# Sixty-four key steps moved behind the first two mixer products, and the result stores moved up

**Profiler page.** The page is one execution under the profiler, slowest core; times in us unless marked ns, Lnnn a source line. Parts: engine busy times, 40 slices in busy tenths (PEclk is TensorE's granted clock), DMA queues, the critical chain, the costliest instruction groups (busy, mean ns, idle before and its releaser), DMA issues.

```text
span 707.0 us, 15035 instructions
## 1 busy us (share of the span) xinstructions
PE 667.5 (94%) x5678; PEld 335.2 (47%) x5678; DVE 323.5 (46%) x808; ACT 182.1 (26%) x383; POOL 260.7 (37%) x398
## 2 busy tenths in 40 slices
PE   6999998998979989998999998999999999999995
PEld 3544655864757556777454554333333333333321
DVE  1492595268698758886121266114102400530025
ACT  3300402467647654443021121001100100110100
POOL 2356255468577675881000005304300610200051
PEclk9999999999989999999999988999999999999999
DMA  8977536158820799998891068999999999999975
GB/s 286 245 202 215 146 117 127 31 185 227 234 59 3 206 301 331 321 276 235 340 420 42 31 267 282 335 415 378 419 408 417 420 421 407 419 426 409 409 257 211
DMA packets 91374, 192.34 MB, mean 272 GB/s; under 512 B 17138, under 2 KB 59538, under 8 KB 85021
## 3 DMA queue, kind: packets, MB, share of 16 engines
q1 hardware_dynamic: 73029, 149.05, 59.5%
q0 software_dynamic: 13408, 34.18, 14.8%
q10 hardware_dynamic: 4864, 8.13, 3.1%
HBM read 174.63 MB, written 17.25 MB: 271 GB/s over the span
## 4 chain that ended last, share of the span: by engine, by line
PE 57%; DVE 6%; issue 1%; ACT 1%; DMA 0%; DVEq 0%; ACTq 0%
PE bank L1610 33%; PE bank L1492 8%; PE bank L1433 2%; DVE xh L2749 1%; PE bank L1515 1%; PE bank L1525 1%; PE bank L1336 1%; PE bank L1648 1%; PE bank L1482 1%; PE bank L1369 1%; PE bank L1339 1%; PE bank L1281 1%; DVE arena L2466 1%; PE bank L1506 1%; PE bank L1328 1%
## 5 line engine op out<-in xcount | busy, mean ns | idle before, releaser
L1610 PE MATMUL bank<-arena,proj 128*32 128x512 f32 x1728 | 236.9, 593 | 2.2 <-DVE proj L2697 1.4
L1610 PEld LDWEIGHTS bank<-arena,proj 128*32 128x32 f32 x1728 | 66.7, 110 | 121.4 <-issue 118.6
L3003 POOL DMA_INDIRECT proj<-normed_rows,idx_of_quads x40 | 44.5, 1112 | 141.7 <-DVE proj L2707 126.3
L2900 POOL DMA_DIRECT2D arena<-in_cache_cmp_kv x128 | 68.6, 536 | 53.4 <-issue 43.1
L2716 DVE TENSOR_TENSOR proj<-proj,bank 128x512 f32<-128x512 f32 x12 | 8.2, 688 | 139.8 <-PE bank L1610 139.8
L1610 PE MATMUL bank<-amT,proj 128*32 128x512 f32 x288 | 70.1, 593 | 0.0
L2907 POOL DMA_DIRECT2D arena<-in_cache_slc_kv x96 | 56.8, 594 | 15.4 <-PE bank L1132 5.8
L1052 PE MATMUL bank<-arena,amT 128*128 128x512 f32 (+1 forms) x128 | 51.5, 558 | 0.1
L1610 PE MATMUL bank<-queries_and_bias,proj 128*32 128x512 f32 x288 | 42.7, 593 | 0.0
L1052 PEld LDWEIGHTS bank<-arena,amT 128*128 128x128 f32 x128 | 24.5, 194 | 23.8 <-issue 14.9
L1833 ACT ACTIVATE arena<-arena,st 128x512 f32<-128x512 f32 (+3 forms) x48 | 26.6, 554 | 31.3 <-DVE st L2377 31.2
(11 more groups left out here) (443 smaller groups left out, 1127.9 us busy)
## 6 DMA issues: line engine op xcount, KB each, us to landing
arena<-in_w_down SPq DMA_DIRECT2D x24, 1024.0 KB, 16.9
arena<-in_w_up SPq DMA_DIRECT2D x10, 2048.0 KB, 17.8
arena<-in_w_gate SPq DMA_DIRECT2D x16, 1024.0 KB, 15.6
arena<-in_cache_cmp_kv POOLq DMA_DIRECT2D x128, 64.0 KB, 2.5
arena<-in_cache_cmp_kv SPq DMA_DIRECT2D x128, 64.0 KB, 2.1
arena<-in_w_gate SPq DMA_DIRECT2D x4, 2048.0 KB, 16.9
amT<-in_w_gate SPq DMA_DIRECT2D x6, 1024.0 KB, 18.0
xh<-in_x_prompt SPq DMA_DIRECT2D x8, 512.0 KB, 6.3
```

The costliest lines, as they stand in the source:

```text
L1610: ins = pe.matmul(dst[part, :], rows[:, part], own if q < TRIO else shared, start=start, stop=stop)
L2900: po.dma_start(sides[:, b // 4, b % 4 * PAGES + k, :], src).then_inc(ld_last, 16)
L3003: po.indirect_dma_start(xg[j % 2][:, q * QD:(q + 1) * QD], None, scratch["n2"].rearrange("n (a c) -> (n a) c", a=QUADS), bass.IndirectOffs ...
```

**Old kernel.**

| what | value |
|---|---|
| median of 3 runs | 709.02 us (708.75 to 710.48) |
| the profiled execution, its own time | 708.69 us |
| its span in the profile | 707.0 us |
| TensorE busy (matmuls) | 667.5 us, 94% of the span |
| VectorE busy | 323.5 us, 46% |
| ScalarE busy | 182.1 us, 26% |
| GpSimd busy | 260.7 us, 37% |

**Task.**

```python
def compress_blocks(kv_cmp, cmp_pos_emb, w_cmp_k, w_cmp_v, k_norm_cmp_g):
    blk = pad_to_blocks(kv_cmp) + cmp_pos_emb[None, None, :, None, None, :]
    kc = jnp.einsum('bnlkd,lde->bnke', blk[:, :, :, 0], w_cmp_k)
    vc = jnp.einsum('bnlkd,lde->bnke', blk[:, :, :, 1], w_cmp_v)
    return rmsnorm(kc, k_norm_cmp_g), vc
...
def pool_mix(u_ext, n_new, pool_w, pool_scale):
    ...
        outs.append(win_sum / cnt[None, :, None] - uf[:, n - n_new:, sl])
    d = jnp.stack(outs, axis=2)
    y = jnp.einsum('bngc,gce->bnge', d, pool_w.astype(jnp.float32)).reshape(b, n_new, POOL_WIDTH)
...
        q, kv_cmp, kv_slc, kv_win, gates, u_pool = in_projection(x, ...)
        o_cmp, o_slc = compressed_and_selected(q, pos, kv_cmp, kv_slc, ...)
        o_win = window_attention(q, ...)
        a = gate_merge(o_cmp, o_slc, o_win, gates)
        h = x + concat(a, pool_mix(...)) @ w_out
        y = h + hier_moe(rmsnorm(h))
```

**Change tried.** All 64 key steps now follow the first two pool products: 16 the first, 48 the second. The mixers three and four, the turns and the start of attention have none. On SyncE the stores of the projected results no longer stand behind the load of `dist` (the table of distances, which attention's logits read and which may land only when all pool products are done); that load now stands between the first and the second sample's value pages.

```diff
-AT_MIX, AT_TURN = 8, 4
-DONE = 4 * AT_MIX + TILES * AT_TURN
+KEYS_AT = 0, 16, 64, 64, 64
...
 def compress_mix(g):
 
-    return [(0, d) for d in range(AT_MIX * g, AT_MIX * (g + 1))]
-
-
-def compress_turn(i):
-
-    return [(0, d) for d in range(DONE - AT_TURN * (TILES - i), DONE - AT_TURN * (TILES - i - 1))]
-
-
-def compress_fill():
-
-    return [(0, d) for d in range(DONE, HD)]
+    return [(0, d) for d in range(KEYS_AT[g], KEYS_AT[g + 1])]
...
             sp.dma_start(sel[0:NS, :, :], a["c_sel"]).then_inc(ld_c0, 16)
 
-            for name in (("pool_p", 3), ("pool_s", 3)):
-                filled(sp, name)
-            sp.dma_start(dist, a["c_dist"]).then_inc(ld_dist, 16)
-
             def store(dst, src, signal=st_out):
...
             operands_free(sp, 0)
-            for b in (2, 4):
-                load_cmp(b, 1)
+            load_cmp(2, 1)
+            for name in (("pool_p", 3), ("pool_s", 3)):
+                filled(sp, name)
+            sp.dma_start(dist, a["c_dist"]).then_inc(ld_dist, 16)
+            load_cmp(4, 1)
...
                 written(last, ("kT", i))
-                for r, d in compress_turn(i):
-                    compress(r, d)
...
             for u in range(AHEAD):
                 p_scores(u)
-                for r, d in share(compress_fill(), AHEAD, u):
-                    compress(r, d)
```

More of the change, by code:

```diff
@@ L1816, in _ @@
                 n = ROWS[i]
-                regroup_all(compress_turn(i))
                 dst = qT[:, :, i * P:(i + 1) * P] if i < 4 else qTs[:, :, :]
@@ L1833, in p_exp @@
                     sc.activation(z, z, ACT.Exp, bias=st[:, m:m + 1], scale=-1.0, accum_out=st[:, d:d + 1]).then_inc(p_e, 1)
-            regroup_all(compress_fill())
             for u in range(AHEAD):
```

**Effect.** New time over old: 1.0065, so slower.

The changed kernel takes 713.13 us (710.31 to 716.32) against 708.49 us of the kernel before (the median of twenty executions; the 709.02 us ahead of the change is that of three), a ratio of 1.0065 with a 95% interval of 1.0051 to 1.0078: slower by 0.65%, 4.6 us. The profiled execution took 716.16 us with a span of 714.5 us, so it lies at the slow end of the runs; its rows show where time goes, and the medians say how much.

What follows compares the result with a forecast made beforehand. The prediction took TensorE to bound the kernel, nearly always busy where the change acts. Its terms, +0.9 + 0.3 + 0.2 - 0.6 = +0.8 us, gave 709.8 us, range 706.5 to 712.0 us.

Steps and rivals of the forecast that it cites:

- hand-overs in the mixers: Mixers three and four: TensorE waits for VectorE's copy of the sample pool, signals about 0.45 us each; +0.9 us.
- start of attention: First scores: without the twelve key steps between them, VectorE's logits set the pace; +0.3 us.
- feeding the long run: Run of 48 key steps: GpSimd is slower than TensorE but starts with a filled ring, both end near 139 us; +0.2 us.
- value steps: First value steps: page wait goes, VectorE still holds the second; copy pair falls from 1.51 towards 0.9 us; -0.6 us.
- the ring of 13 chunks: Key chunk buffer ahead of TensorE: filled when the 48-step run begins, its lead offsets GpSimd's 0.33 us a step.
- price of 0.26 us a step: TensorE's time for a key step, from eight steps in 2.06 us; moving the steps removes no work.
- its strongest way to a slower kernel: Run of 48: the ring's lead fails, steps take 0.35 us, 4.3 us more, 714 us; any slower result had chance 0.17.

Runs made afterwards that it cites:

- the even spread: The changed kernel with 16 key steps behind each of the four pool products and the distances' load ahead of the value pages: 708.62 us, ratio 1.0003.

**Why the prediction was wrong.**

The prediction was 709.8 us, no measurable change, with a range up to 712.0 us; the kernel takes 713.13 us. Its sum was +0.9 us (hand-overs in the mixers), +0.3 us (start of attention), +0.2 us (feeding the long run), -0.6 us (value steps).

- The main cause of the slower kernel is the run of 48 key steps in a row, which GpSimd cannot feed: some 2.5 of the 4.6 us. Two hand-overs without cover (0.9 us) and a lower clock of TensorE in most executions make up the rest, less 0.5 us won at the value steps. The run lasts 13.95 us. With 16 steps behind each of the four pool products 16 steps take 3.82 us, so 48 would take 11.5 us; with GpSimd's chunks copied by half (the other half left out) and all else unchanged the same 48 take 11.12 us. The difference is 2.5 to 2.8 us. The halved copies took the kernel from 4.6 us above the kernel before to 2.4 us above it (710.55 against 708.14 us). With the even spread the kernel took 708.62 us, the time of the kernel before, though attention starts as bare as in the change.
- The step that failed is the claim that 48 steps in a row can be fed, because the ring of 13 chunks is full when the run begins: +0.2 us. By the prediction's own price of 0.26 us a step the run should have taken 12.6 us with these 0.2 us; it took 13.95 us, so the term was 1.6 us, and 2.5 us against the pace that TensorE can keep. The lead of the ring was nearly as forecast. Both rates were off, in directions that add up. A copy of GpSimd was taken as 0.66 us from a stretch in which VectorE copied little; in the run, where VectorE's and GpSimd's copies lie side by side, one comes every 0.73 us, so 0.37 us a step for every second one made (GpSimd's mean over all key chunks rose from 679 to 786 ns, VectorE's from 558 to 766 ns). And a step of TensorE was taken as 0.26 us from groups of eight with their neighbours; in a long run it is 0.23 to 0.24 us. When the run begins at 126.79 us, GpSimd has copied for 10.2 us, so about 28 steps are there and 12 of the run's; the other 36 at 0.37 us take 13.2 us, where 48 steps at 0.24 us would take 11.5 us. GpSimd copied without a pause from 116.56 to 140.07 us, and the run ended 0.7 us later. The rows show the first thirty steps at 0.27 us each and the last eighteen at 0.32 us. The prediction named a run that outpaces its supply as its strongest way to a slower kernel, 4.3 us more and 714 us; the mechanism was right there, and 2.5 us came true. That 714 us lies so near the measured 713.13 us is in part luck, since the clock, which it did not have, made up the rest.
- The hand-overs were right, in size and mechanism: +0.9 us forecast, 0.43 us for each of mixers three and four measured, and none where 16 steps stand behind every pool product. VectorE's copy of the sample pool ends the wait, as forecast: it ended at 144.70 us, ScalarE's at 144.35 us, and the mix product began at 144.81 us.
- The start of attention was forecast at +0.3 us beside the steps that go. At full clock the way from the first score to the key norm is 9.77 us, and before it was 11.25 us with twelve steps in it, 3.3 us; so the bare start costs 1.8 us, not 0.3 us. Each score unit hands its bank to VectorE and waits for it back. But it is given back: with the even spread the steps cost 0.24 us where they cost 0.25 to 0.28 us in small groups, and the whole stretch from the first pool product to the key norm is 43.9 us against 44.0 us before. The prediction had neither the size of that term nor what gave it back.
- What the prediction did not have at all in the stretch that it changed is the clock. In the profiled execution of the change the granted clock is 0.50 between 160 and 164 us, after the starved run, two uncovered hand-overs and a wait of 0.94 us, and the first score and the key norm stand 11.41 us apart instead of 9.77 us: 1.6 us. With spare transposes behind the first scores the clock held there and the kernel took 711.78 us, about 1.3 us less. Which of the pauses brings the clock down stays open: with the halved copies the starved run is gone, yet eight of twelve executions still show a mean clock under 0.985; with the even spread, whose attention starts as bare, four of twelve do. That clock costs the median too: the five of the change's twenty executions with a mean granted clock of 0.985 or more have a median of 711.4 us, the other fifteen one of 713.4 us.
- That the value pages come earlier and gain little was right. They land some 9 us earlier (GpSimd starts on them at 191.7 us, before at 200.3 us), the first value step no longer waits, and the second still waits for VectorE, which selects blocks until 207.6 us. VectorE's pair of copies takes 0.83 us instead of 1.51 us. The delay of the change against the kernel before shrinks by 0.5 us there (184.72 against 179.56 us ahead of it, 214.57 against 209.91 us behind it); 0.6 us was forecast.
- The other half of the change, the stores ahead of the load of the distances, costs nothing: alone on the kernel before it gave 708.73 us against 708.79 us. (The still later place of that load in the change, between the value pages, was not measured by itself.)

The sum by rows, from the first pool product to the key norm, profiled execution of the change against that of the even spread: 2.5 us (starved run) + 0.9 us (hand-overs) + 1.6 us (low clock) = 5.0 us; measured 48.9 - 43.9 = 5.0 us. That execution is among the longest of its twenty, and 7.5 us longer than the profiled one of the kernel before (spans of 714.5 and 707.0 us): it is 4.7 us behind after the first value steps, and it loses 2.8 us more later, where its clock was low for longer (0.57 between 244 and 248 us, where the kernel before has 1.00, and again from 416 to 428 us). So the rows of one execution do not add up to the median. What the median holds follows from the executions sorted by clock: those at the upper mean clock are 2.9 us above the kernel before (711.4 against 708.5 us), which agrees with 2.5 us + 0.9 us - 0.5 us, the starved run and the hand-overs less the gain at the value steps; the fifteen others, with the lower clock, lift the median by the rest of the 4.6 us.

**What to carry to other kernels.**

Work that is moved together runs at the rate of its slowest supplier once the buffer's lead is used up: compare the supplier's time for one step, taken where all suppliers copy at once, with the consumer's time for one step in a run without neighbours, and set the run's length less the lead, times the one, against the whole length, times the other (here 36 x 0.37 = 13.2 us against 48 x 0.24 = 11.5 us). Small pieces spread between other products are cover for hand-overs and time for the suppliers; 16, 16, 16, 16 cost nothing here where 16, 48 cost 4.6 us. Pauses that are cheap one by one can cost once more by TensorE's clock (here 1.6 us in one execution), so check the granted clock of a stretch that a change makes less dense, and that of the whole execution before its rows are set against a median.

**What the runs showed of the hardware that was not expected.**

The chunk copies of VectorE and GpSimd slow each other: the same 128x268 copy takes 558 ns on VectorE in the mean where GpSimd pauses between its copies, and 766 ns where GpSimd copies without a pause; GpSimd's own go from 679 to 786 ns. ScalarE's copies of the same shape do not change (736 and 734 ns). One trace shows it too. In the kernel before VectorE copies two chunks in 0.87 us while GpSimd stands idle, for 3.16 us ahead of its next copies:

```profile
128.29 0.87 DVE L2186 COPY arena<-arena 128x268 f32<-128x268 f32 x2
...
131.11 2.39 POOL L2920 COPY arena<-arena 128x268 f32<-128x268 f32 x4 [3.16 <-PE bank L1132]
```

Beside GpSimd's copies the pair at 118.44 us takes 1.43 us. The earlier stores are not the reason: with the stores alone put forward on the kernel before the means stay at 558 ns on VectorE and 690 ns on GpSimd. The Trainium skill, page "SBUF — State Buffer", section "Who interferes with whom", says that a copy of VectorE that uses two ports and GpSimd's instructions exclude each other at a shared port pair, while ScalarE waits for no one; the trace agrees in the direction, since only VectorE's and GpSimd's copies grow, though no row tells which port mode a copy used.

TensorE's clock fell to its lower level (granted clock 0.50, 1.2 GHz) in a stretch in which no single wait was longer than 0.94 us, and it did not fall in the profiled execution of the even spread, in which the same score units have the same waits of 0.94 and 0.18 us.
